# First quarter of a Hyena and pooling block: filter network's third layer, x0 projection and taps in another order

### What does this kernel compute?

```python
h = rms_norm(x, g_norm)                       # (2048, 1024) on each core
proj = h @ w_in + b_in
x0, x1, v = split(short_conv(proj[hyena]))    # 3 taps, 1024 channels each
# implicit filters: three sine layers of width 64, then w4 and a decay
f = sin(fr * (z @ w1 + b1)); f = sin(fr * (f @ w2 + b2)); f = sin(fr * (f @ w3 + b3))
k = (f @ w4).reshape(L, 2, 1024) * exp(-t * deltas)
v = fft_conv(v * x1, k_fwd, k_bwd) + (v * x1) * d_skip
out_h = (v * x0 * silu(z)) @ w_hyena_out
out_p = (pool_mix(proj[pool]) * silu(proj[pool_z])) @ w_pool_out
x = x + (gate0 * out_h + gate1 * out_p) @ w_out
out = rms_norm(x, g_final)
```

### Which lines change?

In the first quarter alone, the order of instructions on each engine is changed; the work is the same. TensorE runs `filt(4)`, `filt(5)` behind the first `u_proj` and not between the transposes of x, `filt(6)`, `filt(7)` behind the second, and x0's projection and the first transpose of the product ahead of the time filters. ScalarE weaves the third layer's sines and first words between single evictions, and makes all decays after x0's evictions; x0's centre tap comes behind both sets of copies. VectorE does both pairs of taps and both products ahead of the sixteen filter evictions. Banks 4 to 7 pass from x0 to the time filters, so the waits change with them.

```diff
--- before.py
+++ after.py
@@ -500,10 +500,10 @@
...
                         e.wait_ge(i_yh, 8 * q)
-                    else:
-                        e.wait_ge(f_arg, 8)
                 if n >= 4:
                     e.wait_ge(k_ev, n - 3)
+                else:
+                    e.wait_ge(x_ev, n + 1)
                 group(bank(4 + ch % 4), [(HA[:, ts], WB[:, 0:512]), (HA[:, ts], WB[:, 512:1024]),
@@ -539,7 +539,10 @@
...
                         e.wait_ge(ld_wx, 32 * (q + 1))
-                        e.wait_ge(k_ev, 16 * (q + 1))
+                        if q:
+                            e.wait_ge(k_ev, 16 * (q + 1))
+                        else:
+                            e.wait_ge(f_arg, 8)
                     if cc == 1:
@@ -682,18 +685,20 @@
...
                 transpose_x(a)
-                if a == 11:
-                    filt(4)
-                    filt(5)
 
...
                     u_proj(0, 0, 0)
+                    filt(4)
+                    filt(5)
+                    u_proj(0, 0, 1)
                     filt(6)
                     filt(7)
-                    u_proj(0, 0, 1)
                     u_proj(0, 1, 0)
                     u_proj(0, 1, 1)
+                    x0_proj(0, 0, range(1))
+                    u_transpose(0, 0)
+                    x0_proj(0, 0, range(1, 4))
                     for ch in range(16):
@@ -705,8 +710,8 @@
...
                     u_proj(q, 1, 1)
-                x0_proj(q, 0, range(4))
-                u_transpose(q, 0)
+                    x0_proj(q, 0, range(4))
+                    u_transpose(q, 0)
                 u_transpose(q, 1)
@@ -874,14 +879,8 @@
...
                 norm(2 * p - 3)
-            filt_arg(4)
-            filt_arg(5)
             norm(13)
             norm(15)
-            filt_sin(4)
-            first_words(0)
-            filt_sin(5)
-            first_words(1)
             e.wait_ge(ld_par, 80)
@@ -901,11 +900,11 @@
...
 
-            def u_evac(q, cc, w):
+            def u_evac(q, cc, w, rs=range(4)):
                 g = 2 * q + cc
...
                 pb = (pbx, pbv)[w]
-                for r in range(4):
+                for r in rs:
                     n = 8 * g + 4 * w + r
@@ -1043,22 +1042,35 @@
...
                     u_center(0, 0, 0)
+                    filt_arg(4)
+                    filt_arg(5)
+                    u_evac(0, 0, 1, range(1))
+                    filt_sin(4)
+                    u_evac(0, 0, 1, range(1, 2))
+                    first_words(0)
+                    u_evac(0, 0, 1, range(2, 3))
+                    filt_sin(5)
+                    u_evac(0, 0, 1, range(3, 4))
+                    first_words(1)
+                    u_center(0, 0, 1)
                     filt_arg(6)
                     filt_arg(7)
+                    u_evac(0, 1, 0, range(1))
                     filt_sin(6)
+                    u_evac(0, 1, 0, range(1, 2))
                     first_words(2)
+                    u_evac(0, 1, 0, range(2, 3))
                     filt_sin(7)
+                    u_evac(0, 1, 0, range(3, 4))
                     first_words(3)
-                    u_evac(0, 0, 1)
-                    u_center(0, 0, 1)
-                    u_evac(0, 1, 0)
-                    for ch in range(8):
-                        decay(0, ch)
                     u_center(0, 1, 0)
                     u_evac(0, 1, 1)
-                    for ch in range(8, 16):
+                    u_center(0, 1, 1)
+                    x_evac(0, 0, range(1))
+                    u_copy(0, 0)
+                    x_evac(0, 0, range(1, 4))
+                    for ch in range(16):
                         decay(0, ch)
-                    u_center(0, 1, 1)
                     for ch in range(8, 16):
@@ -1076,10 +1088,12 @@
...
                     u_center(q, 1, 1)
-                x_evac(q, 0, range(4))
-                x_center(q, 0)
-                u_copy(q, 0)
+                    x_evac(q, 0, range(4))
+                    x_center(q, 0)
+                    u_copy(q, 0)
                 u_copy(q, 1)
+                if q == 0:
+                    x_center(0, 0)
                 copy_c(q, 0)
@@ -1357,20 +1369,22 @@
...
                 if q == 0:
+                    filt(4)
+                    filt(5)
+                    u_conv(0, 0, 0)
                     net_words(0)
                     net_words(1)
-                    u_conv(0, 0, 0)
                     filt(6)
                     filt(7)
+                    u_conv(0, 0, 1)
+                    u_product(0, 0)
                     net_words(2)
                     net_words(3)
-                    u_conv(0, 0, 1)
-                    u_product(0, 0)
                     u_conv(0, 1, 0)
+                    u_conv(0, 1, 1)
+                    u_product(0, 1)
                     for ch in range(16):
                         filter_evac(0, ch)
-                    u_conv(0, 1, 1)
-                    u_product(0, 1)
                 else:
...
                         filter_evac(q, ch)
```

### Where does the old version spend its time?

One profiled execution on the slowest core, in us unless ns is written; L12 is line 12 of the kernel. 1 busy time (PEld: TensorE's weight loads), 2 busy tenths in 40 slices (PEclk: granted clock), 3 DMA queues, 4 the chain that ended last, 5 costly groups with the idle time before them and its releaser, 6 DMA issues.

```text
span 1053.5 us, 15692 instructions; the slowest of 8 cores (1049.4 to 1053.5 us)
## 1 busy us (share of the span) xinstructions
PE 959.2 (91%) x5553; PEld 542.8 (52%) x5600; DVE 680.9 (65%) x797; ACT 449.1 (43%) x666; POOL 74.2 (7%) x107
## 2 busy tenths in 40 slices
PE   2577799999989989989999998998989999999996
PEld 0433378744458754447774445875444444444443
DVE  1966849996858999684999685899811211212376
ACT  4857733355652443763335565234322122121243
POOL 3100000000000000000000000000000001333200
PEclk9998899999989999999999998999999999999999
DMA  8901211177021156421117802104693407022096
GB/s 267 240 3 21 40 41 61 21 200 195 15 47 43 39 160 139 124 32 41 61 21 201 195 15 46 60 22 154 148 243 115 81 1 160 1 33 48 21 301 238
DMA packets 34084, 102.50 MB, mean 97 GB/s; under 512 B 3731, under 2 KB 5589, under 8 KB 31960
## 3 DMA queue, kind: packets, MB, share of 16 engines
q1 hardware_dynamic: 20526, 77.40, 22.9%
q0 software_dynamic: 12896, 23.60, 14.0%
q10 hardware_dynamic: 586, 0.50, 0.2%
HBM read 109.35 MB, written 15.73 MB: 119 GB/s over the span
## 4 chain that ended last, share of the span: by engine, by line
PE 61%; DVE 20%; issue 9%; ACT 6%; DMA 3%; DVEq 0%; ACTq 0%; POOLq 0%; SPq 0%
PE ps L468 60%; DVE s_AR L1348 3%; DVE s_AR L1317 3%; DMA s_PW<-yps 2%; DVE s_AR L1340 1%; DVE s_AR L1330 1%; DVE s_AR L1328 1%; ACT s_AR L938 1%; DVE s_AR L1309 1%; DVE s_AR L1310 1%; DVE s_AR L1339 1%; PE ps L479 1%; ACT s_AR L834 1%; DVE s_AR L1307 1%; DMA s_AR<-filt_w 1%
## 5 line engine op out<-in xcount | busy, mean ns | idle before, releaser
L468 PE MATMUL ps<-s_AR 128*128 128x256 bf16 (+1 forms) x2290 | 353.3, 311 | 13.7 <-ACT s_AR L938 5.6
L468 PEld LDWEIGHTS ps<-s_AR 128*128 128x128 bf16 x2304 | 226.7, 99 | 132.2 <-issue 20.3
L468 PE MATMUL ps<-s_HT,s_AR 128*128 128x512 bf16 x1024 | 236.8, 384 | 9.5 <-ACT s_AR L918 5.7
L468 PE MATMUL ps<-s_HT,s_PW 128*128 128x512 bf16 x768 | 174.2, 379 | 7.8 <-ACT s_PW L1021 6.8
L468 PEld LDWEIGHTS ps<-s_HT,s_AR 128*128 128x128 bf16 x1024 | 101.1, 99 | 134.2 <-issue 16.9
L1242 DVE SCALAR_TENSOR_TENSOR s_AR<-s_AR,s_cw 128x1536 f32<-128x1536 f32 x96 | 118.9, 1280 | 26.2 <-ACT s_AR L932 20.9
L468 PEld LDWEIGHTS ps<-s_HT,s_PW 128*128 128x128 bf16 x768 | 74.8, 98 | 94.7 <-issue 8.7
L1420 DVE TENSOR_TENSOR s_AR<-ps,s_AR 128x512 bf16<-128x512 f32 x32 | 22.1, 692 | 91.7 <-PE ps L468 91.7
L1427 DVE TENSOR_TENSOR s_AR<-ps,s_AR 128x512 f32<-128x512 f32 x32 | 22.1, 691 | 88.5 <-PE ps L468 88.5
L468 PE MATMUL ps<-s_PW,s_AR 128*128 128x512 bf16 x246 | 59.0, 379 | 2.6 <-DMA s_PW<-yps 2.2
L1232 DVE TENSOR_TENSOR s_AR<-ps,s_AR 128x512 bf16<-128x512 f32 x64 | 41.8, 690 | 28.5 <-PE ps L468 28.2
(11 more groups left out here) (118 smaller groups left out, 1018.0 us busy)
## 6 DMA issues: line engine op xcount, KB each, us to landing
s_AR<-ftab SPq DMA_DIRECT2D x32, 512.0 KB, 3.3
s_AR<-itab SPq DMA_DIRECT2D x16, 1024.0 KB, 11.7
s_AR<-x SPq DMA_DIRECT2D x16, 512.0 KB, 17.3
s_PW<-w_in POOLq DMA_DIRECT2D x16, 512.0 KB, 8.8
s_PW<-x SPq DMA_DIRECT2D x16, 512.0 KB, 5.7
out<-s_PW SPq DMA_DIRECT2D x16, 512.0 KB, 3.7
s_AR<-w_in POOLq DMA_DIRECT2D x8, 512.0 KB, 14.1
yhs<-s_AR SPq DMA_DIRECT2D x4, 1024.0 KB, 6.1
```

The lines of the kernel that those rows point to most:

```text
L468: last = e.matmul(out, lhsT=l, rhs=r, start=(start and i == 0), stop=(stop and i == len(pairs) - 1))
```

### What were the times without the change?

| | |
|---|---|
| median of 3 runs | 1057.27 us (lowest 1057.12) |
| profiled execution | 1055.1 us, span of the slowest core 1053.5 us |
| spans of the 8 cores | 1049.4 to 1053.5 us |
| busy, whole span | TensorE 959.2 us (91%), VectorE 680.9 (65%), ScalarE 449.1 (43%) |
| 60 to 126 us, chain of waits | `u_proj`, ScalarE evictions and centre taps, VectorE taps, filter evictions, x0 |
| VectorE, two `filt` steps (from 76.33 us) | 2.4 us |
| VectorE, two `net_words` (63.90 to 68.58 us) | 4.7 us |
| VectorE, one `u_product` (from 91.80 us) | 2.50 us |
| VectorE, sixteen `filter_evac` (105.1 to 117.7 us) | 12.6 us |
| ScalarE, one `u_center` | 2.1 us; one eviction of 128x512 0.69 us |

### What did the forecast say?

The first quarter's serial chain up to the cosines was the bound: VectorE from 70 us plus 50 us of work, 122 us at the low clock, copies to 124 us, 8 us earlier; 1057.3 - 8 = 1049.3 us, range 1045.5 to 1054.5.

### What happened to the run time?

Faster: a run takes 0.78% less time than it did.

The changed kernel takes 1049.15 us (median of 4 executions, 1046.72 to 1050.35) against 1057.19 us (lowest 1056.86): 8.0 us less, ratio 0.9922 with a 95% interval of 0.9899 to 0.9945. The forecast was 1049.3 us, from 1045.5 to 1054.5. In the first set of experiments (the four up to "taps behind") every execution of the kernel before, and one, two and three of the four executions with the network's move alone, with x0 behind and with the taps behind, had cores at a lower granted clock (0.80 to 0.95) and 1066 us or more, so that no ratio to the kernel before is used for those four, and only executions without such cores are read.

A forecast was written before the change was run, and what follows sets the result against it.

The forecast's parts named there:

- The change is worth what it moves the cosines' start, and the gain stays to the end: First quarter's head: cosines start at about 124 us, 8 us earlier; the order after them is old, so the gain stays.
- VectorE starts at about 70 us and has 50 us of work without waits: VectorE in the first quarter's head: network steps, taps, splits, products and sixteen evictions take 50 us, ending at 120 us.
- The first evictions meet the low clock, so they take 12.6 us and end at 122 us: Filter evictions on VectorE: 12.6 us at a clock of 0.70 instead of 10.4, so the end is 122 us, not 120.
- After the last eviction remain a negated copy and the second set of copies, about 2 us: Between last filter eviction and cosines: only these copies remain, about 2 us; x0's centre and taps run beside the cosines.
- The first u projection comes 2 us earlier: Start of the head: transposes of x lose two network steps (3.73 us), bringing the first u projection about 2 us earlier.
- the gap of 5.71 us before the second u projection: First quarter's head before the change: TensorE said to stand idle 5.71 us ahead of the second u projection.
- If each of three handovers costs about 5 us and the clock falls in the projections, the cosines start at 134 us: Adverse case, ScalarE's handovers to the taps: about 5 us idle each, cosines at 134 us, kernel 1059 us; no chance given.

The follow-up runs named there:

- the first set of experiments: Four kernels: the kernel before with unread filler matmuls in TensorE's idle stretches (1051.74 us), the network's move alone, x0 behind, taps behind.
- taps behind: Changed kernel with the second pair's last taps and second product put back on VectorE behind the sixteen filter evictions; 1052.42 us (one execution).
- the network's move alone: Kernel before with only the third network layer's steps moved as in the changed kernel; 1052.1 us (three executions).
- x0 behind: Changed kernel with x0's four projections and their evictions put back behind the sixteen time filters; 1055.71 and 1056.18 us (two executions).

### Why was the prediction right, and which of its steps were not?

The main cause of the 8.0 us: work that stood between the last filter eviction and the first transform, where everything else waited for it, now runs under VectorE's taps. The work is x0's projection with its evictions and centre tap, VectorE's last taps and product, and half of the copies. That stretch was 14.4 us and is 2.9 us, and the last eviction ends 2.1 us later (115.6 and 117.7 us, median of the cores), so that the first transform, the cosines, starts 9.4 us earlier. With x0's projection alone put back behind the filters the cosines started at 129.9 us against 120.6, and at 130.0 before the change; the whole gain was gone (median span of the cores 1050.6 us, before the change 1050.8). With the last taps and product alone put back behind the evictions they started at 125.6. Either move needs the other: with only the network's steps moved the cosines started at 126.5, so x0's move without the taps' brought 0.9 us, and the taps' without x0's lost 3.4, each together with the earlier copies and the later centre tap. What these two bring by themselves was not run; their lengths are 2.1 us (centre tap) and 2.0 us (four copies).

- **"The change is worth what it moves the cosines' start, and the gain stays to the end": right in direction, off in both sizes.** The forecast had the cosines 8 us earlier, at 124 us. They start 9.4 us earlier on the median core (130.0 to 120.6) and 11.5 us earlier from one slowest core to the other (132.1 to 120.6). The median span fell by 9.0 us (1050.8 to 1041.8), so on a usual core nearly all of it stays. The metric fell by 8.0 us, since it is the slowest of eight cores and the cores now differ more (1039.3 to 1045.9 us, before 1049.4 to 1053.5). That the time of 1049.3 us came out within 0.2 us was luck: too small a gain in the head met a loss behind it that was not in the sum.
- **"VectorE starts at about 70 us and has 50 us of work without waits": right.** On core 1, the slowest after, it started at 68.97 us and was through at 117.68, 48.7 us later, with 0.3 us idle.
- **"The first evictions meet the low clock, so they take 12.6 us and end at 122 us": wrong.** All sixteen took 9.65 us and ended at 117.7. x0's projection keeps TensorE at work up to the filters' matmuls; the idle time ahead of the fifth filter is 1.86 us instead of 4.17, and the granted clock of that stretch is 1.00, where it was 0.70. With x0 behind the filters, TensorE idle for 6.57 us there, the evictions took 11.15 us. This term is 3.0 of the 4.3 us by which the last eviction came earlier than forecast.
- **"After the last eviction remain a negated copy and the second set of copies, about 2 us": right in kind.** It is 2.9 us on every core, 2.04 of it the copies. x0's centre tap and taps did run beside the cosines (120.22 to 127.51 us on core 1), and the lead of the median core was no smaller when the next tables were loaded (9.9 us).
- **"The first u projection comes 2 us earlier": right, 2.3 us on core 1 (58.63 to 56.33), but without worth.** The sum treated it as the start of VectorE's work and so as part of the gain. With the network's third layer put back where it stood and the two other moves kept, the kernel took 1047.4 us, ratio 0.9927, and the cosines started at 120.9 us. TensorE's gap of 5.7 us ahead of the third projection was back and cost 0.3 us, for VectorE reached its last taps 0.3 us later (95.8 against 95.5). Alone, with the rest in the old order, the network's move brought 3.5 us at the cosines (126.5 against 130.0). Gains of moves on one chain are not to be added. The prediction also puts the gap of 5.71 us before the second u projection; the row is that of the third and fourth.
- **"If each of three handovers costs about 5 us and the clock falls in the projections, the cosines start at 134 us": did not come, and does not add up.** Three times 5 us on top of 124 us is 139 us. The idle times of VectorE ahead of its taps were 2.77, 1.99 and 5.86 us before the change (core 6) and none after it (core 1); the clock did fall, in x0's projection, and cost nothing ahead of the cosines.
- **What the sum left out: the clock as a cost of the old order.** With 62 matmuls that nobody reads put into the idle stretches of the old order, and nothing else changed, the cosines started 4.8 us earlier, the next stage's tables loaded 6.4 us earlier (the changed kernel: 9.9), and the median core fell from 1050.8 to 1044.4 us. With 39 such matmuls in the idle stretches of the new order no time was gained that can be told from the noise (1046.3 us, ratio to the kernel before 0.9913, against 0.9922 for the changed kernel; the cosines started 0.5 us later). So about half of what the new order gains ahead of the cosines could be had from the clock alone in the old order; the new order gets it otherwise, since its slow stretch (within 89 to 106 us) lies where VectorE sets the pace. The two causes overlap and are not to be added: with fillers in both, the new order still starts its cosines 4.1 us earlier (121.1 against 125.2).

The Trainium skill ("Perfetto Trace Analysis", Matmul Optimizations) says that the matmul engine scales its power with utilization, so that it matters to issue matmuls back to back in batches. The traces agree: on core 1, 64 matmuls took 13.97 us at a granted clock of 1.00 behind a filled gap and 16.63 us at 0.82 behind an idle one. The Trainium skill (the same page, Optimization Strategies) also advises, where that engine is idle, to work on the engines that block the critical path. The runs agree: a gap of TensorE of 5.7 us put back beside that path cost at most 0.3 us, and work taken off the path brought the 9.4 us.

What stays open is the loss behind the head. From the slowest core before to the slowest after, the lead was 11.6 us when the first quarter's inverse tables were loaded (209.51 to 197.91), 11.1 at the last product store (764.29 to 753.15), 10.8 at its reload (778.75 to 767.97), 9.1 when the output stage's first loads began (877.33 to 868.23) and 7.4 at the first further load (995.15 to 987.74). The last two stretches ran for 98.6 and 117.8 us before and for 100.3 and 119.5 us after, with as much work. On the median core there is hardly such a loss (9.9 us of lead at the first of these points, 9.1 at the second, 9.0 at the end), so it belongs to single cores, and the granted clock goes with it in two places. Between the product store and its reload it was 0.88 on cores 1 and 2 of the changed kernel, the two slowest, and 1.00 on every other core of both kernels; only on these two did the next stretch take over 100 us (100.3 and 100.2), though at a clock of 1.00. And the last stretch took 119.5 us at a mean clock of 0.99 on six cores after the change and on four before, and 117.8 us at 1.00 on the others. Why a core takes the one or the other was not tried.

### What carries over to other kernels?

Look at what stands between the last item of a long series and the first step that needs all of it, and move every piece of it that depends on nothing in the series ahead; then see whether the engine that sets the pace has work of its own to cover it. Before reading an idle stretch of TensorE as lost time, ask both whether the stretch is on the chain and whether matmuls on the chain run slow behind it: fillers in the idle stretches measure the second in one run. When a change has several parts, take each one back from the finished kernel, since a part that gains alone (3.5 us here) may be worth nothing with the others.

### What did the runs show of the hardware?

- Matmuls without use kept the granted clock at 1.00 through stretches that had stood at 0.73 to 0.82 (core 1, 81 to 98 and 105 to 116 us), at 0.22 us each (26 in 5.78 us). They took nothing measurable from VectorE: its network steps beside them took 0.42 and 0.69 us, as without them, and the sixteen filter evictions behind and partly beside them 9.67 us, as in the changed kernel.
- The cost of an idle stretch of TensorE comes behind it. Where TensorE had stood still for 4.17 us, three early filter evictions on VectorE came 1.28 us apart instead of 0.65, since each waited for a filter's matmuls at the low clock; where it had stood still for 1.86 us, the sixteen came 0.60 us apart.
- The same 24 matmuls, the first of the cosines, took 2.78 us on three cores of the changed kernel and 4.04 to 4.45 us on the five others, and 2.78 us on all eight with matmuls without use ahead of them. What decides between the cores was not tried.
